# Products without use in front of eleven waits of TensorE, in a kernel of two transformer blocks

## What was changed

A table names thirteen places at eleven waits: in front of the rows of the norms, of the products that apply the norm of a set of heads, or of a unit of a linear layer. There TensorE first waits until the PSUM bank that the next linear result will take has been read out, and then multiplies a constant matrix, `spread`, 128 of its columns as weights and 512 as the moving side, into that bank, as often as the table says, 103 times in all. `spread` is fp32r. Nobody reads these products; the next real result in the bank overwrites them.

```diff
--- before.py
+++ after.py
@@ -301,6 +301,11 @@
 HIGH_OF = [(SPLIT[u] % (4 if u < len(HEAD) - 4 else HIGH)) if UNITS[u][0].split else None for u in range(len(UNITS))]
 
 
+WARM = {("n1", "A"): 10, ("n1", "B"): 9, (("fg", 0, 0), 0): 14, ("n2", "A"): 9, ("n2", "B"): 8, (("dq", 0), 0): 11,
+        ("n3", "B"): 4, (("ff", 0), 0): 6, ("apply", "kb"): 8, (("oA", 3), 2): 9, (("oF", 0, 0), 3): 5, (("oF", 1, 0), 3): 5,
+        (("qkv", 4), 0): 5}
+
+
 def before(of):
     last, out = {}, []
     for u, b in enumerate(of):
@@ -727,10 +732,18 @@
         def mm(e, o, lhsT, rhs, start, stop):
             return e.matmul(o, lhsT, rhs, start=start, stop=stop, skip_group_check=True)
 
+        def pe_warm(e, *place):
+            b = LINS[banks.turn.get(LINS, 0) % len(LINS)]
+            if place in WARM and banks.holds.get(b) is not None:
+                e.wait_ge(*at("out", *banks.holds[b]))
+            for _ in range(WARM.get(place, 0)):
+                mm(e, psum[b][:, :], spread[:, 0:128], spread[:, 0:512], True, True)
+
         def pe_unit(e, name, n, held, operands, ready=None):
 
             L = LIN[name]
             u, k0, k1 = L.us[n], L.cuts[n], L.cuts[n + 1]
+            pe_warm(e, name, n)
             e.wait_ge(*at("lo", u) if L.split else at("landed", u))
             sets = [(q, x) for q, members in enumerate(L.groups) for x in range(len(members))]
             steps = [(kt, q, x) for kt in range(k0, k1) for q, x in sets]
@@ -924,6 +937,7 @@
             yield from pe_head_rstd(e, "kb", 4, tmpA)
             yield
             yield
+            pe_warm(e, "apply", "kb")
             for p in range(3):
                 if p < 2:
                     pe_apply(e, "kb", 1, p, (2 * p, 2 * p + 1))
@@ -1017,6 +1031,7 @@
                 yield
 
         def pe_rows(e, name, which, n, Z):
+            pe_warm(e, name, which)
             o = claim(e, SIDE[0:2], "rows", name, which)
             e.wait_ge(*at("diagonal", name, which))
             for x in range(n):
```

## What the kernel has to compute

```python
def first_block(x, c, ctx, c_ctx, ...):
    for i in range(DEPTH):                       # DEPTH = 2
        sh_l, sc_l, g_l = [m[:, None, :] for m in modulation(c, ada_w[i], ada_b[i])]
        h_lat = modulate(x, sh_l, sc_l)          # layer norm, scale, shift
        if i % 2 == 0:
            ...
            o_lat, o_ctx = attention_mixer(h_lat, h_ctx, ...)
        else:
            o_lat = fourier_mixer(h_lat, w_in_fourier[j], w_out_fourier[j])
        x = post_norm(x, o_lat, g_l, ln_g[i], ln_b[i])
    return x

def second_block(x, ...):
    h = x
    for layer in range(DEPTH_2):                 # DEPTH_2 = 1
        n = rms_norm_2(h, norm_mix_w[layer])
        h = h + token_mixer(n, positions, w_in[layer], ...)
        n = rms_norm_2(h, norm_ffn_w[layer])
        h = h + conv_gated_mlp(n, w_ffn_in[layer], conv_ffn_w[layer], w_ffn_out[layer])
    return rms_norm_2(h, norm_final_w)
```

## Baseline

| | |
|---|---|
| Median of 3 runs | 2864.88 us (2863.77 to 2868.73) |
| The profiled execution's own time | 2870.98 us |
| Its span in the trace | 2869.2 us |
| PE (TensorE matmul) busy | 2740.0 us (95%), 22070 instructions |
| DVE (VectorE) busy | 1810.0 us (63%) |
| ACT (ScalarE) busy | 1248.3 us (44%) |
| Mean granted TensorE clock | 0.98 |
| Chain that ended last | PE 66%, DVE 7%, ACT 2%, issue 2% |

### Its profile

The page is one execution under the profiler, slowest core; times in us unless marked ns, Lnnn a source line. Parts: engine busy times, 40 slices in busy tenths (PEclk is TensorE's granted clock), DMA queues, the critical chain, the costliest instruction groups (busy, mean ns, idle before and its releaser), DMA issues.

```text
span 2869.2 us, 50365 instructions
## 1 busy us (share of the span) xinstructions
PE 2740.0 (95%) x22070; PEld 2593.9 (90%) x22070; DVE 1810.0 (63%) x2228; ACT 1248.3 (44%) x1375; POOL 272.0 (9%) x330
## 2 busy tenths in 40 slices
PE   6899999997999999989999999998999999999998
PEld 3598877787988998989999999998999999999998
DVE  2358866787777545557555555696666775467753
ACT  4333444444543344435434436545444443344444
POOL 0022102120111000002132130003000000000000
PEclk9899999998999999999999999999999999999999
DMA  9867535574676554445555554440345555555554
GB/s 374 325 229 254 196 130 183 211 274 152 244 254 228 199 193 174 162 140 186 179 176 172 177 174 150 147 177 16 101 165 192 193 194 193 199 191 193 192 193 142
DMA packets 93035, 546.87 MB, mean 191 GB/s; under 512 B 12657, under 2 KB 12817, under 8 KB 47889
## 3 DMA queue, kind: packets, MB, share of 16 engines
q1 hardware_dynamic: 69552, 466.39, 45.9%
q0 software_dynamic: 20480, 67.13, 6.9%
q10 hardware_dynamic: 2784, 10.15, 0.9%
HBM read 541.51 MB, written 2.10 MB: 189 GB/s over the span
## 4 chain that ended last, share of the span: by engine, by line
PE 66%; DVE 7%; ACT 2%; issue 2%; DVEq 0%; ACTq 0%
PE bank L728 66%; DVE r L2158 2%; ACT r L1461 1%; DVE f L2728 1%; PE bank L788 1%; DVE f L2792 0%; ACT f L1823 0%; DVE f L2789 0%; DVE f L2805 0%; DVE f L2195 0%; DVE f L2540 0%; DVE f L2781 0%; DVE f L2557 0%; ACT L1811 0%; DVE r L2563 0%
## 5 line engine op out<-in xcount | busy, mean ns | idle before, releaser
L728 PE MATMUL bank<-r,r 128*128 128x256 f32 (+1 forms) x19596 | 2400.6, 284 | 48.0 <-DVE r L2158 23.0
L728 PEld LDWEIGHTS bank<-r,r 128*128 128x128 f32 x19596 | 2333.1, 190 | 104.6 <-DVE r L2158 31.7
L2158 DVE TENSOR_TENSOR r<-f,r 128x2048 fp32r<-128x2048 f32 (+2 forms) x447 | 960.9, 2151 | 686.9 <-ACT r L1461 684.9
L1461 ACT CAST r<-f 128x2048 fp32r<-128x2048 f32 (+2 forms) x447 | 791.9, 1774 | 853.3 <-PE bank L728 614.9
L728 PE MATMUL bank<-f,f 128*128 128x128 f32 (+9 forms) x1992 | 324.1, 379 | 59.7 <-DMA f<-in_units 21.8
L728 PEld LDWEIGHTS bank<-f,f 128*128 128x128 f32 (+2 forms) x1992 | 218.4, 178 | 120.6 <-issue 54.5
L2195 DVE SCALAR_TENSOR_TENSOR f<-f,f,f 128x512 f32<-128x512 f32 x240 | 179.8, 749 | 54.8 <-DMA f<-in_later 39.9
L3053 POOL DMA_DIRECT2D f<-in_later x256 | 137.5, 537 | 796.2 <-DVE f L2195 472.9
L2728 DVE SCALAR_TENSOR_TENSOR f<-f,f,f 128x255 f32<-128x255 f32 (+1 forms) x272 | 133.7, 494 | 8.8
L1478 ACT COPY f<-bank 128x512 f32<-128x512 f32 x149 | 84.0, 585 | 110.5 <-PE bank L728 104.9
L3062 POOL TENSOR_TENSOR f<-f,f 32x512 f32<-32x512 f32 x24 | 62.7, 2614 | 655.2 <-DVE f L2666 655.2
(11 more groups left out here) (234 smaller groups left out, 921.4 us busy)
## 6 DMA issues: line engine op xcount, KB each, us to landing
f<-in_units SPq DMA_DIRECT2D x346, 1024.0 KB, 4.8
f<-in_units SPq DMA_DIRECT2D x124, 768.0 KB, 4.3
f<-in_later POOLq DMA_DIRECT2D x256, 256.0 KB, 4.1
f<-in_units SPq DMA_DIRECT2D x8, 576.0 KB, 4.3
f<-in_x ACTq DMA_DIRECT2D x2, 1024.0 KB, 12.7
f<-in_ctx ACTq DMA_DIRECT2D x2, 1024.0 KB, 12.0
f<-in_x_turned ACTq DMA_DIRECT2D x1, 2048.0 KB, 12.9
out<-f SPq DMA_DIRECT2D x4, 256.0 KB, 4.2
```

Of the source, the lines that this page charges most:

```text
L728: return e.matmul(o, lhsT, rhs, start=start, stop=stop, skip_group_check=True)
L1461: e.copy(unit_view(high[HIGH_OF[u]][1], u), unit_view(raw[RAW_OF[u]][0], u)).then_inc(*up("w_hi", ("hi", u)))
L2158: e.tensor_tensor(unit_view(raw[RAW_OF[u]][1], u), unit_view(raw[RAW_OF[u]][0], u), unit_view(high[HIGH_OF[u]][1], u).bitcast(F32), ALU.su ...
```

## Forecast, written ahead of the run

TensorE was taken to bound the kernel, busy for 95% of the span. Returned clock of 10.5 us plus 2 us, less about 1.5 us for overrunning products, made 11 us less: 2854 us, range 2847 to 2863 us.

## Measured

Change in run time: -0.17%.

The changed kernel takes 2863.66 us (median of 20 runs) against 2868.57 us for the kernel before beside it (20 runs): 4.9 us less, a ratio of 0.9983 with a 95% interval of 0.9975 to 0.9991. The forecast was 2854 us in a range of 2847 to 2863 us, so the time lies just above the range and the gain, 2.6 to 7.2 us by the interval, is less than half of the 11 us forecast (which were counted from the 2864.88 us of three runs).

The account below looks back on a forecast made before the run.

Parts of the forecast that it names:

- The rows of the norms n1 and n2: Half of each 2.04 us group of rows behind the norm's sums returns, 2.0 us together, and 1.6 us at the next norm.
- The attention's third output: At 665 us, behind a 3.23 us wait, 48 products take 8.34 us against 5.72 us later; 2.6 us come back.
- Behind n3: At 2129 to 2137 us the clock is at 0.50 and TensorE alone sets the pace afterwards; about 3 us come back.
- The second Fourier output: At 1195 to 1200 us, 1.3 us come back on the path.
- Four more low stretches: At 340, 700, 915 and 1290 us, 8 us more are possible, but VectorE paces what follows, so 2 us counted.
- The price of a product: Each added product of 512 columns takes 0.24 us at full clock, so 4 to 14 take 1.0 to 3.4 us.
- The 1.5 us counted for products that overrun: Products that outlast their wait, as the 8 in a wait of 1.59 us, take back about 1.5 us.
- The way in which it could end slower: Clock falls during filled waits: products take 0.48 us each, overrun each wait by about 1 us, near 2875 us; slower 0.08.

## Afterwards

### Why the gain was less than half of the forecast

The main cause: the returned clock shortens the kernel only where TensorE's own products lie between two steps of another engine's chain. The traces show gains at six of the thirteen filled places, in front of the rows of the first two norms (two places each), of one head norm (kb) and of one attention output. Behind the norms and at the Fourier outputs VectorE sets the pace, and there the clock came back for nothing. With 53 products at those six places the kernel ran at a ratio of 0.9976 (0.9966 to 0.9986) to the one before; with all 103 at 0.9983 (0.9975 to 0.9991); with 25 in five of the remaining places at 1.0005 (0.9992 to 1.0017). The second cause: the forecast took its prices from one trace, and at some places the clock was low for longer in it than in others of the same kernel. Of the 11 us, the 3 us behind n3 and the 1.3 us at the second Fourier output did not come at all, and the 2.6 us at the attention output came as 0.9 us on average.

Point by point, each stretch being measured between the same two VectorE instructions in eight traces (two of the kernel before, one of the changed kernel, five of kernels with products at some of the places):

- **The rows of the norms n1 and n2, forecast 2.0 and 1.6 us.** Right in mechanism and nearly in size. n1's rows took 11.13 to 11.15 us in three traces without products and 9.30 to 9.31 us in five with them, 1.8 us less. n2's took 9.4 to 9.9 us without and 8.5 with, on average 1.2 us less.
- **The attention's third output, forecast 2.6 us from 48 products in 8.34 us.** Right in mechanism, wrong in size. The forecast took its price from one trace. In three traces without products the stretch was 16.67, 15.70 and 14.10 us: the same 48 products took 8.34, 7.37 and 5.71 us, the first two behind a wait of 3.23 us and the last behind 0.99 us. With products it was 14.0 to 14.9 us. The average gain is 0.9 us, less than the spread of the traces without products.
- **Behind n3, forecast 3 us because TensorE alone sets the pace there.** This step failed. With products the stretch took 36.3 and 36.6 us, without them 37.25 us twice and 35.85 us twice: no gain on average. VectorE took the gain. With products the first 48 matmuls behind the rows ended 7.2 us after them, and without products 8.6 to 8.7 us after them in the two shorter traces. The second 48 ended at 14.2 us in all four, because with products TensorE waited 1.28 us for VectorE's normed input. Only the two longer traces, in which the clock was low for 10 us and not for 7, ended them later, at 15.5 us; the price of 3 us came from one of these. The products also cost something: the four found the clock already fallen behind 24 products of one column, ran in 2.00 us where 1 us was reckoned, and VectorE's next step came 0.3 to 0.7 us later behind its last one before the rows than without them. With VectorE's input taken out of the first block (it read another tile), the products gained 1.0 us there.
- **The second Fourier output, forecast 1.3 us.** This step failed. The products kept the clock up, but each of two groups of 24 then waits for VectorE's split of its input, 0.75 and 1.22 us. The stretch took 14.32 us with them and 14.32 to 14.42 us without.
- **Four more low stretches, counted with 2 us of a possible 8 because VectorE paces what follows.** That reason was right, and it held at n3 and at the second Fourier output too, where the forecast didn't apply it. The four gave less than 1 us in sum. At kb 21.55 us stand against 23.16 to 24.07 us in three of the four traces without products; in the fourth the clock stayed up by itself, 21.55 us. That is 1.5 us less on the average of the four. The first layers behind n1 and n2 gained nothing: with 53 products the one behind n1 began at a clock of 0.50 and took 34.27 us, with 103 it began at 1.00 and took 34.27 us, VectorE being busy for 3.90 of 4 us in both; the one behind n2 took 25.7 us in all eight traces. The first Fourier output became longer, 17.0 to 17.8 us in four traces with products there and 16.3 us in three of four without, the fourth 18.1: with its first 24 matmuls at full clock TensorE came to the second wait sooner, stood there for 2.7 us instead of 1.2, and the clock fell in that wait or within 2 us behind it.
- **The price of a product, estimated at 0.24 us,** was 0.26 us at full clock and 0.50 us at half. The 1.5 us counted for products that overrun were too much: the second groups of rows of n1 and n2 started about 0.1 and 0.2 us late, which the gains above contain, and n3's rows 0.3 to 0.7 us late.
- **The way in which it could end slower,** that the clock falls in the filled waits all the same, came true at n3, and behind the products of the first Fourier output, and cost some tenths of a microsecond at each, not 10 us.

The average gains are 1.5 us at kb, 0.9 at the attention output, 1.8 at n1's rows and 1.2 at n2's, 5.4 us together, and the first Fourier output takes back about 0.7 us. That leaves about 4.7 us, and 4.9 us were measured. The agreement is in part luck, as one trace of each kernel stands behind the averages. With the 8 products at kb left out of the 53 the kernel took 2867.94 us, a ratio of 1.0000 (0.9988 to 1.0011), so the products at the norms and the attention output, 3.9 us by the stretches, did not show at the end without them; why has not been settled.

Two longer stretches are not shown to be a price of the products. The last 117 us of the kernel were 0.35 to 0.75 us longer in the three traces with products at n3. In two of these, the changed kernel's among them, a cast of ScalarE waited 3.5 to 3.9 us for a transfer and TensorE then stood 0.17 and 0.56 us for ScalarE; in the third the clock fell under the last small matmuls. And in two of the four traces with products at the late qkv block (five in the token mixer) the clock fell twice some 55 us behind them, which cost 2.5 and 4.6 us; in the four without products there it did not. Whether that is chance, two of four can't tell.

About 52 us less at half clock (63 us against 115 us) were worth 4.9 us. The Trainium skill, TensorE: Matmul & The Clock Gate, section HAM oscillation, takes the time lost as half of the throttled time; by that the 52 us would give 26 us as an estimate. The runs here disagree: with 53 products the kernel had about 92 us at half clock, 29 us more than with 103, and was no slower. In n1's rows, which TensorE paces, it is near: two groups of 2.04 us at half clock gave back 1.8 us.

### What to carry to other kernels

Price a low clock by the stretch between two steps of the engine that ends it, not by the matmuls that run slowly: each group of n1's rows, between two VectorE steps, gave back 0.9 us, while a whole layer that ran at half clock beside a busy VectorE gave nothing. Products that keep the clock up belong only in front of the former; here 53 of 103 gave the whole gain. Take the price of a low stretch from two or three traces of the same kernel, since one trace shows stretches that the next one doesn't have.

### What the runs showed of the hardware

The clock falls in one execution and not in the next at the same instructions with nearly the same wait ahead. PE's timeline at 16 small products of a head norm, in the first trace of before and in that of the changed kernel, with no new products close by:

```profile
1811.43 2.67 PE L728 MATMUL bank<-f,f 128*32 128x256 f32 x16 [2.24 <-ACT f L1594]
```

```profile
1802.04 3.62 PE L733 MATMUL bank<-f,f 128*32 128x256 f32 x16 [2.28 <-ACT f L1609]
```

They take 2.67 us in one and 3.62 us in the other, and in the second trace of the kernel before, without any product, 3.59 us behind a wait of 2.28 us. The stretch around this place (1310 to 1860 us) is 1.1 to 1.5 us longer in four of the eight traces, with and without products. The Trainium skill, TensorE: Matmul & The Clock Gate, section What's actually happening, calls the count of slow matmuls at a kernel's start run-variable, since the monitor runs on by itself and doesn't start with the kernel. The traces agree that it varies from run to run, here in the middle of a kernel; they do not show the reason.

An engine that the profile shows as busy can still lose its clock: at n3 in the changed kernel the granted clock fell to half right behind 24 products of one column that filled 2.97 us of PE's timeline.
